# First two units of a macaron FFN by column halves of the tokens, with the input chunks loaded in another order

### What does this kernel compute?

```python
def rms_norm(x, g):
    y = xf * lax.rsqrt(jnp.mean(xf * xf, axis=-1, keepdims=True) + EPS)
    return (y * g.astype(jnp.float32)).astype(x.dtype)
def swiglu(x, wg, wu, wd):
    return (jax.nn.silu(x @ wg) * (x @ wu)) @ wd
...
    x = x + 0.5 * swiglu(rms_norm(x, g_ffn1), w_ffn1_gate, w_ffn1_up, w_ffn1_down)
    y, st = hybrid_mixer(rms_norm(x, g_mix), pos, C, n, m, R, w_in, b_gates, g_gn_mlstm, g_gn_ret, w_out)
    x = x + y
    x = x + 0.5 * swiglu(rms_norm(x, g_ffn2), w_ffn2_gate, w_ffn2_up, w_ffn2_down)
```

### Which lines change?

Units 0 and 1 are made in four passes: first column half with k tiles 0 to 3, second half with k tiles 0 to 3, then the first and the second half with k tiles 4 to 7. The first half needs chunks 0 and 1 and the first 16 tokens of chunk 2 (EARLY), which are loaded and transposed by themselves; the rest of chunk 2, chunk 3 and the sample are loaded behind the first four quarters of the weights, and are transposed between products, into other banks. The first gain is loaded, transposed and copied by itself. Splits of the input are made per column half. The squares of all chunks but the first, the sum of the sample and norm_sums_of(0) move into unit 2, and the split of unit 3's weights moves ahead of the first eviction. What is left out below renames waits to match.

```diff
-    X_ORDER = (0, 1, NC, 2, 3)
-
+    EARLY = TH - 2 * P
     SAMPLE_PARTS = P // TS
     SAMPLE_COLS = D // SAMPLE_PARTS
     SAMPLE_TURNS = SAMPLE_COLS // P
     assert TS * SAMPLE_PARTS == P and SAMPLE_TURNS * P * SAMPLE_PARTS == D
-    X_PIECES = [(c, half) for c in X_ORDER for half in ((0, 1) if c < NC else (0,))]
-    X_BY_ACT = (2, 1)
-    X_BY_DVE = [piece for piece in X_PIECES if piece != X_BY_ACT]
+    X_MOVED = ((0, 0), (0, 1), (1, 0), (1, 1), "early", (2, 0), (2, 1), (3, 0), (3, 1), NC)
+    X_BY_DVE = ((0, 0), (1, 0), "early", (1, 1), (3, 0), NC, (3, 1))
+    X_BY_ACT = ((0, 1), (2, 0), (2, 1))
...
             def load_x(c):
-                if c == NC - 1:
-                    sp.dma_start(x_tok[:, c, 0:D // 2], x_prompt[0, CH[c], 0:D // 2]).then_inc(x_loaded[c], 16)
-                    sp.dma_start(x_tok[:, c, D // 2:D], x_prompt[0, CH[c], D // 2:D]).then_inc(x_end_loaded, 16)
+                if c == 2:
+                    sp.dma_start(x_tok[EARLY:P, c, :], x_prompt[0, 2 * P + EARLY:3 * P, :]).then_inc(x_loaded[c], 16)
                 elif c < NC:
                     sp.dma_start(x_tok[:, c, :], x_prompt[0, CH[c], :]).then_inc(x_loaded[c], 16)
                 else:
@@ -624,17 +625,18 @@
 
             load_x(0)
             load_x(1)
-            load_x(NC)
-            load_x(2)
+            sp.dma_start(x_tok[0:EARLY, 2, :], x_prompt[0, 2 * P:2 * P + EARLY, :]).then_inc(x_early_loaded, 16)
             def load_quarter(u, q):
                 k = slice(q * DT // 4, (q + 1) * DT // 4)
                 sp.dma_start(w_raw[:, u, k, :], w_rows((w_ffn1_gate, w_ffn1_up)[u])[:, k, 0:P]).then_inc(quarter_loaded[u][q], 16)
 
             load_quarter(0, 0)
-            load_x(3)
             load_quarter(1, 0)
             load_quarter(0, 1)
             load_quarter(1, 1)
+            load_x(2)
+            load_x(3)
+            load_x(NC)
             sp.dma_start(w_raw[:, 0, DT // 2:DT, :], w_rows(w_ffn1_gate)[:, DT // 2:DT, 0:P]).then_inc(w_loaded[0], 16)
...
-                if t < 2:
-
-                    pe.wait_ge(x_taken, len(X_BY_DVE) - 2 * (1 - t))
-                    pe.wait_ge(x_taken_act, 1)
-                    return
...
+            def move_x(piece):
+
+                c, half = piece
+                pe.wait_ge(x_loaded[c], 16)
+                bank = dense[c][:, half, :] if c < 2 else X[:, half + 2 * (c - 2), :]
+                for k in range(DT // 2):
+                    j = half * DT // 2 + k
+                    last = nc.tensor.transpose(bank[:, k * P:(k + 1) * P], x_tok[:, c, j * P:(j + 1) * P], ident[:, :])
+                last.then_inc(x_moved, 1)
+
             def first_products():
 
                 parts = {"hh": (w_hi, xg[0]), "hl": (w_hi, xg[1]), "lh": (w_lo, xg[0])}
-                order = [(0, "hh", 0), (1, "hh", 0), (0, "lh", 0), (0, "hh", 1), (1, "hh", 1), (0, "hl", 0), (1, "hl", 0), (1, "lh", 0)]
-                for k in range(2, DT):
-                    order += [(0, "hh", k), (1, "hh", k), (0, "lh", k - 1), (1, "lh", k - 1), (0, "hl", k - 1), (1, "hl", k - 1)]
-                order += [(0, "lh", DT - 1), (0, "hl", DT - 1), (1, "lh", DT - 1), (1, "hl", DT - 1)]
-                for m, (u, part, k) in enumerate(order):
-                    w, x = parts[part]
-                    if part == "hh":
-                        if k < DT // 2:
-                            pe.wait_ge(quarter_hi[u], k // 2 + 1)
+                order = [(0, "hh"), (1, "hh"), (0, "lh"), (0, "hl"), (1, "lh"), (1, "hl")]
+                for half, ks in ((0, range(DT // 2)), (1, range(DT // 2)), (0, range(DT // 2, DT)), (1, range(DT // 2, DT))):
+                    for u, part, k in [(u, part, k) for k in ks for u, part in order]:
+                        if (half, u, part, k) == (0, 0, "hh", 2):
+                            pe.wait_ge(gains_loaded, 16 * 5)
+                            pe.wait_ge(gains_ready, 1)
+                            nc.tensor.transpose(X[:, 3, 0:5 * DT], gain_rows[:, :], ident[0:5 * DT, 0:5 * DT]).then_inc(gains_moved, 1)
+                        if (half, u, part, k) == (0, 0, "hh", 3):
+                            pe.wait_ge(x_early_loaded, 16)
+                            move_x((2, 0))
+                            move_x((2, 1))
+                        w, x = parts[part]
+                        if part == "hh":
+                            if k < DT // 2:
+                                pe.wait_ge(quarter_hi[u], k // 2 + 1)
+                            else:
+                                pe.wait_ge(w_hi_ready, u + 1)
+                            pe.wait_ge((first_xg_hi, xg_hi_ready)[half], k + 1)
+                        elif part == "hl":
+                            pe.wait_ge((first_xg_lo, xg_lo_ready)[half], k + 1)
+                        elif k < DT // 2:
+                            pe.wait_ge(quarter_lo[u], k // 2 + 1)
                         else:
-                            pe.wait_ge(w_hi_ready, u + 1)
-                        pe.wait_ge(xg_hi_ready, k + 1)
-                    elif part == "hl":
-                        pe.wait_ge(xg_lo_ready, k + 1)
-                    elif k < DT // 2:
-                        pe.wait_ge(quarter_lo[u], k // 2 + 1)
-                    else:
-                        pe.wait_ge(w_lo_ready, u + 1)
-                    for half in range(2):
+                            pe.wait_ge(w_lo_ready, u + 1)
                         last = nc.tensor.matmul(bank_of(u)[:, half, 0:TH], w[:, u, k, :], x(k)[:, half * TH:(half + 1) * TH],
                                                 start=part == "hh" and k == 0, stop=part == "hl" and k == DT - 1)
-                    if part == "hl" and k == DT - 1:
-                        last.then_inc(unit_done, 1)
-                    if (u, part, k) == (1, "hl", DT - 2):
-                        norm_sums_of(0)
+                        if half and part == "hl" and k == DT - 1:
+                            last.then_inc(unit_done, 1)
+                    if half == 0 and ks[0] == 0:
+                        pe.wait_ge(x_taken, X_BY_DVE.index("early") + 1)
+                        move_x((3, 0))
+                        pe.wait_ge(gains_ready, 2)
+                        move_x((3, 1))
+                        pe.wait_ge(x_loaded[NC], 16)
+                        pe.wait_ge(x_taken_act, X_BY_ACT.index((2, 0)) + 1)
+                        for j in range(SAMPLE_TURNS):
+                            last = nc.tensor.transpose(X[:, 0, j * P:(j + 1) * P], x_tok[:, NC, j * P:(j + 1) * P], ident[:, :])
+                        last.then_inc(x_moved, 1)
+
+            def sum_sample():
+
+                pe.wait_ge(picks_ready, 1)
+                pe.wait_ge(x_summed, 2)
+                nc.tensor.matmul(X[0:TS, 0, 0:1], sample_pick[:, :], x_sums[:, NC:NC + 1], start=True, stop=True)\
+                    .then_inc(sample_summed, 1)
...
+                        pe.wait_ge(x_taken, len(X_BY_DVE))
+                        product(s, bank_of(t), *xg, range(2), True, False)
+                        sum_sample()
+                        product(s, bank_of(t), *xg, range(2, 6), False, False)
+                        norm_sums_of(0)
+                        product(s, bank_of(t), *xg, range(6, DT), False, True).then_inc(unit_done, 1)
+                        continue
...
+            move_x((0, 0))
+            move_x((0, 1))
+            pe.wait_ge(first_gain_loaded, 16)
+            nc.tensor.transpose(X[:, 3, 0:DT], gain_rows[0:DT, :], ident[0:DT, 0:DT]).then_inc(gains_moved, 1)
+            move_x((1, 0))
+            move_x((1, 1))
+            pe.wait_ge(x_early_loaded, 16)
+            for j in range(DT):
+                last = nc.tensor.transpose(X[:, 2, j * EARLY:(j + 1) * EARLY], x_tok[0:EARLY, 2, j * P:(j + 1) * P],
+                                           ident[0:EARLY, 0:EARLY])
+            last.then_inc(x_moved, 1)
             turn_dummies(KEEP_WARM)
             ffn(0, 0)
...
-                    if u + 2 < 2 * STD:
+                    if u + 2 < 2 * STD and (n or u != 1):
                         split_hi(0, s + 2, 0)
+                    if n == 0 and u == 0:
+                        square_x(1, NC)
+                        square_x(2, 1)
+                        square_x(3, 2)
+                        square_x(4, 3)
+                        split_hi(0, s + 3, 0)
...
+            def take_x(piece):
+
+                c, half = piece
+                act.wait_ge(x_moved, X_MOVED.index(piece) + 1)
+                bank = dense[c][:, half, :] if c < 2 else X[:, half + 2 * (c - 2), :]
+                skip = EARLY if c == 2 else 0
+                a = half * DT // 2
+                nc.scalar.activation(xT[:, a:a + DT // 2, c * P + skip:(c + 1) * P],
+                                     bank.rearrange("p (k d) -> p k d", d=P)[:, :, skip:P], ACT.Copy).then_inc(x_taken_act, 1)
+
+            def first_xg_to_hi(half, j):
+
+                cols = HALF_COLS[half]
```

(166 more changed lines are left out.)

### Where does the old version spend its time?

How to read it: one execution, slowest core, us unless ns; L and a number is a source line. 1 busy time by engine, 2 the same in 40 slices (tenths; PEclk the granted TensorE clock), 3 DMA queues, 4 the chain that set the end, 5 groups by cost and what they waited for, 6 DMA issues and landing times.

```text
span 1040.5 us, 20875 instructions
## 1 busy us (share of the span) xinstructions
PE 1029.4 (99%) x8235; PEld 1024.6 (98%) x8235; DVE 788.4 (76%) x1496; ACT 514.1 (49%) x943; POOL 216.7 (21%) x191
## 2 busy tenths in 40 slices
PE   9999999999999999999999999999999999999996
PEld 8999999999999999999999999999999999999996
DVE  6985589997899986554755556588558899789996
ACT  6453366644666664433232223445336664466654
POOL 1101221212122111310332223210012222222210
PEclk9999999999999999999999999999999999999998
DMA  8439787888878576445354224543777887987852
GB/s 229 116 62 199 172 176 170 175 177 180 179 163 173 102 149 126 77 67 83 67 81 75 69 70 73 144 92 87 178 161 155 178 176 167 188 177 171 179 108 98
DMA packets 216154, 142.13 MB, mean 137 GB/s; under 512 B 8684, under 2 KB 213652, under 8 KB 215928
## 3 DMA queue, kind: packets, MB, share of 16 engines
q1 hardware_dynamic: 159784, 110.46, 40.9%
q0 software_dynamic: 56192, 30.31, 23.0%
q10 hardware_dynamic: 80, 0.02, 0.0%
HBM read 135.80 MB, written 3.29 MB: 134 GB/s over the span
## 4 chain that ended last, share of the span: by engine, by line
PE 96%; DMA 1%; DVE 1%; issue 1%; ACT 0%; SPq 0%; DVEq 0%; ACTq 0%
PE dense L885 44%; PE dense L761 35%; PE core_banks L885 7%; PE core_banks L761 3%; PE dense L831 1%; DMA sum_ident<-sq 1%; PE core_banks L1131 1%; PE core_banks L1116 1%; PE core_banks L1134 1%; PE core_banks L1106 1%; DMA x_tok<-in_x_prompt 1%; PE core_banks L1143 0%; PE core_banks L1100 0%; PE core_banks L1102 0%; PE core_banks L1017 0%
## 5 line engine op out<-in xcount | busy, mean ns | idle before, releaser
L1319 ACT ACTIVATE w_hi<-w_src 128x512 fp32r<-128x512 f32 x182 | 113.2, 628 | 93.6 <-PE dense L885 52.2
L1319 ACT ACTIVATE w_hi<-w_raw 128x512 fp32r<-128x512 f32 x182 | 112.0, 628 | 74.2 <-PE dense L885 45.2
L885 PE MATMUL dense<-h_op,w_hi 128*128 128x272 f32 x768 | 147.1, 290 | 0.0
L1782 DVE TENSOR_TENSOR w_lo<-w_raw,w_hi 128x512 fp32r<-128x512 f32 x182 | 124.0, 689 | 28.6 <-ACT w_hi L1319 26.5
L1782 DVE TENSOR_TENSOR w_lo<-w_src,w_hi 128x512 fp32r<-128x512 f32 x182 | 123.9, 688 | 26.8 <-ACT w_hi L1319 26.3
L761 PE MATMUL dense<-xg_hi,w_hi 128*128 128x272 f32 x672 | 141.5, 292 | 0.0
L761 PE MATMUL dense<-xg_hi,w_lo 128*128 128x272 f32 x672 | 138.4, 288 | 0.0
L761 PE MATMUL dense<-xg_lo,w_hi 128*128 128x272 f32 x672 | 138.1, 287 | 0.0
L885 PE MATMUL dense<-x_op_hi,w_lo 128*128 128x272 f32 x432 | 124.5, 288 | 0.0
L885 PE MATMUL dense<-x_late_hi,w_lo 128*128 128x272 f32 x432 | 124.5, 288 | 0.0
L885 PE MATMUL dense<-x_late_hi,w_hi 128*128 128x272 f32 x432 | 124.4, 288 | 0.0
(11 more groups left out here) (366 smaller groups left out, 2388.9 us busy)
## 6 DMA issues: line engine op xcount, KB each, us to landing
w_raw<-in_w_ffn_up SPq DMA_DIRECT2D x43, 512.0 KB, 5.0
w_src<-in_w_ffn_gate SPq DMA_DIRECT2D x36, 512.0 KB, 5.5
w_raw<-in_w_in SPq DMA_DIRECT2D x31, 512.0 KB, 9.2
w_src<-in_w_ffn_gate POOLq DMA_DIRECT2D x36, 256.0 KB, 5.8
w_raw<-in_w_ffn_up POOLq DMA_DIRECT2D x36, 256.0 KB, 5.7
w_src<-in_w_ffn_down SPq DMA_DIRECT2D x16, 512.0 KB, 5.7
w_raw<-in_w_ffn_down SPq DMA_DIRECT2D x16, 512.0 KB, 5.6
w_raw<-in_w_ffn_down SPq DMA_DIRECT2D x16, 384.0 KB, 5.6
```

Source lines behind the costliest of these rows:

```text
L885: last = nc.tensor.matmul(out, w[:, k, :], x, start=o in OPENS and k == 0 and m == 0, stop=k == KH - 1 and m == 2, skip_group_check=o not ...
L1319: nc.scalar.activation(block_of(w_hi, n, o), source(e, o), ACT.Copy).then_inc(block_hi, 1)
L1782: nc.vector.tensor_tensor(block_of(w_lo, n, o), source(g % 2, o), block_of(w_hi, n, o).bitcast(F32), ALU.subtract)\
```

### How fast was the old version?

| | |
|---|---|
| median of 3 runs | 1042.59 us (1041.88 to 1042.71) |
| profiled execution | 1042.24 us, span 1040.5 us |
| TensorE matmul (PE) busy | 1029.4 us, 99% of the span |
| VectorE (DVE) / ScalarE (ACT) busy | 788.4 us (76%) / 514.1 us (49%) |
| TensorE's share of the chain that ended last | 96% |
| from 4.00 to 11.76 us | PE busy 6.40 us, DVE 5.25, ACT 5.42, DMA 315 GB/s |
| mean granted TensorE clock | 0.997 of full speed |

### What was expected?

TensorE was taken as the limit from the first product on. Start 8.2, products 12.0, transposes 2.5 and waits 1.9 put unit 2 at 24.6 us; with later delays, 0.6 to 1.5 us lost: 1043.3 us, range 1041.2 to 1044.8.

### What happened to the run time?

Slower: a run takes 0.52% more time than it did.

The changed kernel takes 1047.93 us (median of 6 runs, 1047.46 to 1048.51), the kernel before beside it 1042.65 us: a ratio of 1.0052, 95% interval 1.0039 to 1.0065. It is slower by 5.3 us.

The account below looks back on a forecast made before the run.

Parts of the forecast that it names:

- what the forecast summed up to unit 4: Delay of TensorE up to the start of unit 4: 0.6 to 1.5 us lost, giving 1043.3 us.
- TensorE limits from the first product on, so only the start of later units counts.: From the first product to the end: waits nearly all matmuls, the change worth its effect on when unit 2 and later start.
- Products start at 8.2 us, unit 2 at 24.6 us.: Units 0 and 1: first product 3.6 us sooner; 8.2 + 12.0 + 2.5 + 1.9 us to unit 2, where it was 24.8.
- the wait at the second half: Start of the second column half: TensorE waits about 1.1 us for VectorE's copies and ScalarE's split.
- the 12.0 us for 96 products: Units 0 and 1: the 96 products keep their 12.0 us on TensorE, from 88 in 11.16.
- First eviction near 30.8 us.: VectorE's first eviction, 1.58 us after the norm sums begin in unit 2: near 30.8 us, not at 24.61.
- Unit 4's low part is ready at 38.3 us, TensorE wants it at 37.4 and waits up to 0.9 us.: Unit 4's weights: 8.7 us after the first eviction, less 1.2 moved ahead; adds up to 0.9 us unless some is hidden.
- After that VectorE catches up.: Behind unit 4's weights: VectorE makes up its lag, with no further loss put into the sum.

### Why the prediction had the direction and missed the size

**Main cause.** The change moves the norm sums from the end of units 0 and 1 into unit 2, six of whose eight k tiles now stand ahead of them. VectorE can evict nothing before it has 1/rms, so its first eviction starts at 32.04 us instead of 24.61. Behind units 0 to 7 comes a stage of pairs, made in blocks of 12 matmuls. From the first eviction to 67.9 us, when the eighth and last tile ahead of that stage is out, VectorE is idle for 1.7 us in all. Of the 7.4 us it gets back the 1.2 us of work that the change moved ahead of the first eviction, and 0.3 us more: a copy on ScalarE, which stands behind the high part of the eighth tile and frees the bank for the first pair's third block, is 5.9 us late. In the kernel before it had ended 0.64 us before TensorE needed the bank. So the third block begins 5.3 us later: TensorE comes to the pair 2.9 us late (63.59 us for 60.66), and the wait for the copy adds 2.4 us. The loss is 5.3 us. With the sums put back and the column halves kept, the kernel took 1043.6 us, where the kernel before beside it took 1042.4; with the sums moved in the kernel before, and the loads, transposes and products of its first two units left as they were, 1046.8 us.

The late start of later units, step by step (us later than in the kernel before; what the forecast summed up to unit 4 was 0.6 to 1.5 us):

| | later by |
|---|---|
| unit 2 starts (without the norm sums that the kernel before had made by then) | 0.9 us |
| unit 3 starts (norm sums 0.77 us and the sample's sum now made in unit 2) | 2.1 us |
| unit 4 starts (its low part late) | 2.8 us |
| first block of the pair | 2.9 us |
| third block of the pair | 5.3 us |

The steps of the forecast:

- *TensorE limits from the first product on, so only the start of later units counts.* True of the kernel before and the root of the miss. VectorE was busy for 76% of the span, but from the first eviction on it was nearly always busy, with 0.64 us in hand at the pair. The Trainium skill, Perfetto Trace Analysis, section "Optimization Strategy", says that the most contended engine can change between regimes of a kernel. The trace of the changed kernel agrees: the chain that ended last is on TensorE until 31 us, in VectorE's queue from 32 to 68 us, and on TensorE again behind it.
- *Products start at 8.2 us, unit 2 at 24.6 us.* They start at 9.00 us, and unit 2 at 25.73, so 1.1 us was missed. Chunk 1 was transposed from 6.22 us and not from 5.62; the wait at the second half was 1.16 us for 1.1 forecast. The row behind the 12.0 us for 96 products (88 in 11.16 us) gives 12.2. Against the kernel before, counted without the sums (24.82 less 0.77), unit 2 starts 1.7 us later in spite of the earlier first product: 19 transposes, that wait and smaller ones outweigh the 2.8 us gained. With the sums put back, this stage alone left 1.2 us of loss in the medians (ratio 1.0010, 1.0001 to 1.0019).
- *First eviction near 30.8 us.* 32.04: the 1.1 us above, and 0.25 us because unit 2's matmuls up to the sums took 4.85 us with the sample's sum between them, not 4.6; from the sums to the eviction it was 1.46 us, for 1.58 forecast.
- *Unit 4's low part is ready at 38.3 us, TensorE wants it at 37.4 and waits up to 0.9 us.* The reading of VectorE's queue was right there, but both came later: the low part was ready at 39.54 us (it began at 38.32), and unit 4 could have begun at about 38.9 (unit 3 began at 32.91, and a unit takes 5.97). Matmuls waited for 0.5 us, weight loads for 0.7. TensorE was 2.8 us late at this point, so terms of the sum up to here were 1.3 us too small at its upper end.
- *"After that VectorE catches up."* The step that failed. Nothing had been read for it. The low part of unit 4's weights began 6.2 us late (38.32 for 32.10), and the copy at the pair began 5.9 us late (68.55 for 62.64): over 30 us VectorE recovered 0.3 us. When 1.22 us of its work was taken out of that stretch, the third block came 1.13 us sooner after the first eviction, as a queue without slack would have it.

So 0.7 us were forecast, the sum said 0.6 to 1.5 us, and 5.3 us were measured. The forecast followed the lag to the first place where TensorE meets it (0.7 us, at unit 4) and stopped there; the larger payment, 2.4 us, came 29 us later. That the forecast pointed to slower was worth little: it gave 0.69 to a time within 0.2% of the kernel before and 0.18 to a slower one, and the time came out 0.5% above.

What stays open is the size of one run: the sums moved in the kernel before cost 4.4 us, where the lag at the third block gives 3.2 (66.90 us for 63.66). Its four times spread from 1046.14 to 1048.02 us. In the one that was traced, 1047.3 us, the blocks behind that wait took 1.6 us longer than in the kernel before, with some 3 us at half clock among them, and the wait at the first down product was 0.88 us for 0.73: together 5.0 us at the first down product (87.62 us for 82.65). What the other three did isn't shown. Nor was it tried what the changed kernel takes with the copy ahead of the high part of the eighth tile in ScalarE's order.

### What carries over to other kernels?

When a change delays the first item of a secondary engine's queue, take its lag from the row where it starts and follow it along that engine's queue, past every place where the main engine uses one of its results. A lag does not fade unless the trace shows idle time that can take it, and idle time counts only where the engine waits for something that isn't itself late for the same reason: here VectorE's queue had, before the change, 2.0 us of idle time in which it waited for ScalarE; ScalarE waited for VectorE in turn, and 0.3 us of a lag of 6.2 were taken up. A busy share of 76% over the whole span says nothing about that. Look also at operations that need nothing from the late engine but stand behind one that does, as the copy on ScalarE did. Scale factors that gate all evictions (a norm's 1/rms) belong as early in the main engine's order as their inputs allow: the main engine pays their time (0.77 us here) wherever they stand, the engine that evicts pays for the place.

### What did the runs show of the hardware?

Around the wait at the first pair's third block TensorE's granted clock fell in some executions. Granted clock of the profiled changed kernel by stretch (from:to, length, busy us and count of PE, clock as a share of full, DMA share, GB/s), and the matmuls behind the wait:

```profile
68.00:70.00 2.00, 1.01 (x4) 0.69 0.00 0
70.00:72.00 2.00, 2.00 (x11) 0.50 0.00 0
72.00:74.00 2.00, 2.00 (x17) 0.95 0.00 0
```

```profile
68.98 0.59 PE L915 MATMUL dense<-x_op_hi,w_hi 128*128 128x272 f32 x1 [2.23 <-ACT sq L1367]
69.38 0.43 PE L915 MATMUL dense<-x_op_lo,w_hi 128*128 128x272 f32 x1
69.60 0.43 PE L915 MATMUL dense<-x_op_hi,w_lo 128*128 128x272 f32 x1
```

At 0.50 (1.2 of 2.4 GHz) matmuls start 227 ns apart instead of 125, and the third block's 12 products took 2.9 us instead of 1.5. TensorE was fully busy before the gap. The clock fell inside it, 0.2 us before the block began: it was 1.00 up to 68.76 us and 0.50 from 68.78. In a second profiled execution of the same kernel, the wait of 2.23 us was there and the clock stayed at 1.00:

```profile
68.00:70.00 2.00, 0.76 (x6) 1.00 0.00 0
70.00:72.00 2.00, 2.00 (x19) 1.00 0.00 0
```

That execution took 1047.94 us, the one with the fall 1047.68, so the half clock is not what makes the kernel slow. Of six profiled executions with a wait of 1.8 to 2.5 us at this place (the changed kernel twice, and four kernels with the norm sums inside unit 2 as well), two showed the lower clock: this one, and that of the kernel before with the sums moved, where the fall came 1.5 us after the wait of 2.54 us had ended (1.00 from 66.90 to 68.40 us, 0.50 from 68.45 to 71.80). The Trainium skill, TensorE: Matmul & The Clock Gate, section "Part 1: The HAM clock gate", says that the clock is set to half or full by how busy the engine has been recently. Both falls came inside or behind a gap, which agrees; the same gap of 2.23 us also passed without one, and no run here shows what decides it.
